# Routing of a tile split into four parts, spread over the next tile's step

**Profile.** One profiled execution on the slowest core, in us unless ns is written; L12 is line 12 of the kernel. 1 busy time (PEld: TensorE's weight loads), 2 busy tenths in 40 slices (PEclk: granted clock), 3 DMA queues, 4 the chain that ended last, 5 costly groups with the idle time before them and its releaser, 6 DMA issues. The chain is left out here.

```text
span 1157.0 us, 13480 instructions
## 1 busy us (share of the span) xinstructions
PE 984.0 (85%) x5387; PEld 552.3 (48%) x5387; DVE 429.2 (37%) x970; ACT 178.6 (15%) x378; POOL 231.8 (20%) x233
## 2 busy tenths in 40 slices
PE   7999999999788899888898986259999999994583
PEld 4666666655447456656565653223333333331231
DVE  0434332576002445566656744203211111110066
ACT  1222232011012101111011100011111111110012
POOL 1011110320015402231323112221211112101047
PEclk9999999999895789999999998569999999998787
DMA  6011110311608031130114033925999999995094
GB/s 261 19 37 37 37 37 19 73 37 45 176 20 296 0 91 44 40 119 10 46 37 155 10 109 115 385 59 199 387 415 420 411 408 394 392 387 220 0 336 164
DMA packets 61149, 186.52 MB, mean 161 GB/s; under 512 B 22920, under 2 KB 36264, under 8 KB 51528
## 3 DMA queue, kind: packets, MB, share of 16 engines
q1 hardware_dynamic: 34320, 157.20, 35.4%
q0 software_dynamic: 8208, 19.09, 4.4%
q10 hardware_dynamic: 18560, 9.38, 2.9%
HBM read 164.75 MB, written 30.01 MB: 168 GB/s over the span
## 5 line engine op out<-in xcount | busy, mean ns | idle before, releaser
L369 PE MATMUL pj<-xT,wblk 128*128 128x384 f32 (+1 forms) x960 | 299.9, 474 | 19.1 <-DMA xT<-in_xt_dram 8.4
L369 PEld LDWEIGHTS pj<-xT,wblk 128*128 128x128 f32 x960 | 183.2, 192 | 130.6 <-issue 16.6
L1710 PE MATMUL e<-space,xgT 128*32 128x512 f32 x1056 | 171.4, 595 | 7.0 <-issue 5.8
L1105 PE MATMUL b<-space 128*128 128x512 f32 x288 | 143.6, 645 | 16.9 <-DVE xt L1421 16.9
L1105 PEld LDWEIGHTS b<-space 128*128 128x128 f32 x288 | 56.2, 205 | 79.8 <-issue 61.1
L1710 PE MATMUL e<-space,acT 128*32 128x512 f32 x576 | 86.8, 592 | 0.7 <-ACT acT L1779 0.7
L1710 PE MATMUL e<-szT,acT 128*32 128x512 f32 x192 | 86.3, 592 | 0.0
L1710 PEld LDWEIGHTS e<-space,xgT 128*32 128x32 f32 x1056 | 46.4, 110 | 66.6 <-issue 61.3
L1823 DVE SCALAR_TENSOR_TENSOR ac<-sg,lst,e 128x256 f32<-128x256 f32 x24 | 11.5, 480 | 165.3 <-ACT sg L1775 165.3
L1710 PE MATMUL e<-qkvT,xgT 128*32 128x512 f32 x480 | 72.5, 606 | 0.0
L1658 POOL DMA_INDIRECT picked_dram<-yo,lst x24 | 24.1, 1004 | 229.8 <-PE e L1696 184.1
(11 more groups left out here) (313 smaller groups left out, 1155.5 us busy)
## 6 DMA issues: line engine op xcount, KB each, us to landing
space<-in_w_gate_up_dram SPq DMA_DIRECT2D x22, 2048.0 KB, 22.0
space<-in_w_down_dram SPq DMA_DIRECT2D x25, 1024.0 KB, 12.6
qkvT<-in_w_gate_up_dram SPq DMA_DIRECT2D x11, 2048.0 KB, 17.0
wblk<-in_wcol_dram SPq DMA_DIRECT2D x20, 512.0 KB, 3.4
szT<-in_w_down_dram SPq DMA_DIRECT2D x8, 1024.0 KB, 18.9
picked<-picked_dram SPq DMA_DIRECT2D x8, 1024.0 KB, 6.6
qkvT<-h_dram SPq DMA_DIRECT2D x9, 512.0 KB, 11.0
space<-in_w_out_dram SPq DMA_DIRECT2D x1, 4096.0 KB, 21.7
```

Source lines behind the costliest of these rows:

```text
L369: last = pe.matmul(pj[par][:, bank * 512:bank * 512 + m], wblk[par][:, k, :], xT[:, k, a:a + m], start=(k == 0), stop=(k == KT - 1))
L1105: last = pe.matmul(b[6 + half][:, :], src[:, kk, :], wout[:, k, half * 512:(half + 1) * 512], start=(k == H), stop=(k == H - 1))
L1710: last = pe.matmul(out[at, :], lhsT[:, at], theirs if j == GROUP - 1 else mine, start=start, stop=stop)
```

**Old kernel.**

- time, median of 3 (lowest to highest): 1154.92 us (1152.85 to 1159.08)
- profiled execution: time, span: 1158.83 us, 1157.0 us
- busy share: TensorE, VectorE, ScalarE, GpSimd: 85%, 37%, 15%, 20%
- 560 to 580 us: TensorE busy, VectorE busy, granted clock: 17.01 us, 14.14 us, 0.93
- 580 to 600 us: the same: 17.35 us, 10.49 us, 0.93
- 640 to 660 us: the same: 18.61 us, 13.36 us, 1.00

**Task.**

```python
mix = concat(A, B) @ w_out                       # A: gated delta rule, 4 heads; B: causal pooling
h = layer_norm(ALPHA * x + mix)
lg = h @ w_rg + b_rg                             # 4 groups
pg = softmax(lg); onehot_g = one_hot(argmax(lg), 4)
le = (h @ w_re + b_re).reshape(B, L, 4, 8)       # 8 experts in each group
le_sel = einsum('blge,blg->ble', le, onehot_g)
top_v, top_i = top_k(le_sel, 2)
wk = softmax(top_v) * sum(pg * onehot_g)
y = layer_norm(ALPHA * h + experts(h, top_i, wk))
```

**Modification.** Line by line: `choose` is cut into `choose_group`, `choose_experts` and `weights_of`. The place in the lists (`place`) was already a part of its own. For tile `r - 1`, `choose_group` now runs in the next tile's step behind the moments of the layer norm, `choose_experts` between the mask of `Y` and the update of the state (in the last step behind `normalise`), and `weights_of` right ahead of `place`. ScalarE's two exponentials (`weigh`) move from the end of the step to a place ahead of the next tile's copies of `hT`. So `take_mix` stands directly behind the addition that makes the logits. Arithmetic and the number of instructions stay the same.

```diff
--- before.py
+++ after.py
@@ -1275,6 +1275,13 @@
                     def flat(a):
                         return a[:, :, :].rearrange("p h d -> p (h d)")
 
+                    def weigh(r):
+
+                        e.wait_ge(top_ready, r + 1)
+                        act.activation(e4[:, :], logits[:, 0:G], ACT.Exp, bias=nmx[:, :]).then_inc(gexp_ready, 1)
+                        e.wait_ge(gap_ready, r + 1)
+                        act.activation(ex[:, :], dl[:, :], ACT.Exp).then_inc(ex_ready, 1)
+
                     def step(p, i, a, r):
                         if a == SAMPLE:
                             e.wait_ge(ks_raw, 1)
@@ -1304,6 +1311,8 @@
                             e.wait_ge(turned, p + 1)
                             wait(e, qsum1, p)
                             act.activation(sq[:, 1, :], b[4][:, :], ACT.Square).then_inc(sq_ready, 1)
+                        if r is not None and r >= 1:
+                            weigh(r - 1)
                         if r is not None:
                             if r == 0:
                                 e.wait_ge(state_out[1], 16)
@@ -1315,12 +1324,8 @@
                             e.wait_ge(h_turned2, r + 1)
                             act.activation(hT[:, H:, :].rearrange("p k t -> p (k t)"), b[0][:, :], ACT.Copy
                                            ).then_inc(hT_ready, 1)
-                        if r is not None:
-                            e.wait_ge(top_ready, r + 1)
-                            act.activation(e4[:, :], logits[:, 0:G], ACT.Exp, bias=nmx[:, :]).then_inc(gexp_ready, 1)
-                            e.wait_ge(gap_ready, r + 1)
-                            act.activation(ex[:, :], dl[:, :], ACT.Exp).then_inc(ex_ready, 1)
                     steps(step)
+                    weigh(LAST)
                     e.wait_ge(h_last, 16)
 
                 @block.vector
@@ -1369,7 +1374,7 @@
                         link(dve.tensor_reduce(sm[:, :], scratch, AX.X, ALU.max))
                         link(dve.tensor_scalar(onehot, scratch, sm[:, :], None, ALU.is_equal))
 
-                    def choose(r):
+                    def choose_group(r):
 
                         n = ORDER[r]
                         first_max(logits[:, 0:G], C("w4"), mx[:, :], g4[:, :], ohg[:, :])
@@ -1379,6 +1384,9 @@
                         le = logits[:, G:].rearrange("p (g n) -> p g n", n=EPG)
                         link(dve.tensor_tensor(lem[:, :, :], le, bc(ohg[:, :], EPG), ALU.mult))
                         link(dve.tensor_reduce(les[:, :], lem[:, :, :].rearrange("p g n -> p n g"), AX.X, ALU.add))
+
+                    def choose_experts(r):
+
                         first_max(les[:, :], C("w8"), m1[:, :], e8[:, :], oh1[:, :])
                         link(dve.scalar_tensor_tensor(out=les[:, :], in0=oh1[:, :], scalar=NEG, in1=les[:, :],
                                                       op0=ALU.mult, op1=ALU.add))
@@ -1391,6 +1399,10 @@
                         link(last)
                         dve.tensor_tensor(both[:, :], pick[0][r % 2][:, :], pick[1][r % 2][:, :], ALU.add
                                           ).then_inc(both_ready, 1)
+
+                    def weights_of(r):
+
+                        n = ORDER[r]
                         e.wait_ge(gexp_ready, r + 1)
                         link(dve.tensor_reduce(pg[:, :], e4[:, :], AX.X, ALU.add))
                         e.wait_ge(ex_ready, r + 1)
@@ -1476,6 +1488,8 @@
                             dve.tensor_tensor(spread(X), expand(xc, i), block_mask(), ALU.mult).then_inc(x_ready, 1)
                         if r is not None:
                             moments(r)
+                        if r is not None and r >= 1:
+                            choose_group(r - 1)
                         if whole_tile:
                             if a is not None:
                                 e.wait_ge(u_done, a + 1)
@@ -1491,6 +1505,8 @@
                             e.wait_ge(y32_done, i)
                             dve.tensor_tensor(Y[:, :, :], heads(b[0]), mid(C("m32"), H), ALU.mult
                                               ).then_inc(y32_ready, 1)
+                        if r is not None and 1 <= r < LAST:
+                            choose_experts(r - 1)
                         if a == SAMPLE:
                             split_values(0)
                         elif a is not None:
@@ -1512,6 +1528,8 @@
                                                      ).then_inc(osum_ready, 1)
                         if r is not None:
                             normalise(r)
+                        if r == LAST:
+                            choose_experts(r - 1)
                         if whole_tile:
                             e.wait_ge(p32_done, i)
                             dve.tensor_tensor(XT[:, :, :], XT[:, :, :], heads(b[2]), ALU.subtract
@@ -1559,14 +1577,17 @@
                             e.wait_ge(qsum1, p + 1)
                             dve.tensor_scalar(qeps[:, p, :], qsum[:, :], L2_EPS, HD * RMS_EPS, ALU.add, ALU.mult)
                         if r is not None:
+                            if r >= 1:
+                                weights_of(r - 1)
                             e.wait_ge(lg_done, r + 1)
-                            wait(e, gexp_ready, r)
                             if r >= 1:
                                 place(r - 1)
                             dve.tensor_tensor(logits[:, :], b[1][:, 0:G + NE], brt[:, :], ALU.add).then_inc(lg_ready, 1)
-                            e.wait_ge(lg_ready, r + 1)
-                            choose(r)
                     steps(step)
+                    e.wait_ge(lg_ready, NT)
+                    choose_group(LAST)
+                    choose_experts(LAST)
+                    weights_of(LAST)
                     e.wait_ge(fixed, 1)
                     place(LAST)
```

**Estimate beforehand.** The prediction took TensorE, working through its list with waits in each mixer step, to set the time. Bank wait 16.5 + clock 5 + last step 3 - late parts 1 = 23.5 us gained, so 1131.5 us, between 1120 and 1142 us.

**After the run.** The kernel now needs 2.3% less time.

The changed kernel takes 1130.28 us (median of four runs, 1128.24 to 1132.64); the kernel before took 1155.1 us beside it (1152.85 to 1159.08). The ratio is 0.9767, with a 95% interval of 0.9742 to 0.9792: 24.8 us, or 2.3%, are gone. The profiled executions have spans of 1157.0 and 1126.3 us. That is a larger difference than that of the medians, and part of it lies ahead of the change: the first logits of the mixer stage stand at 457.32 us in the trace of before and at 452.20 us in that of after, and nothing that the change moves comes earlier; another 2.4 us lie behind the stage.

A forecast was written before the change was run, and what follows sets the result against it.

The forecast's parts named there:

- Step one: Mixer stage, first output projection: the addition ends before TensorE wants the banks, so the whole 16.5 us wait goes.
- The step on the clock: Projection behind the wait for the banks: up to 1.7 us more back in a step; 5 us of about 10 counted.
- The step on the gaps: VectorE: group part 1.4 us meets a 2.35 us gap, experts' part 2.6 us one of 2.85; 1 us off for lateness.
- the last step: End of the mixer stage: residual starts 4.3 us sooner, gives back 1.4 us to the group part; 3 us gained.
- The way to the other side: Experts' part delays state update, normalisation, attention output 2.6 to 4 us in seven steps; 1166 us; slower by over 0.5%: 0.03.

**Why the prediction was right.**

The forecast was 1131.5 us, and the kernel took 1130.28 us. The main cause is that TensorE no longer waits for VectorE to empty the two banks of the output projection: this wait fell from 16.5 to 0.5 us in the six fullest steps. The second is that TensorE runs less of its work at a low clock: for the same matmuls in these steps it was busy for 181.2 us instead of 188.0 us. Both show in the traces, and experiments tell what they hung on. Ratios are times as a share of the kernel before beside them; the change's is 0.9767.

- Step one said that the routing, 6.3 us long in the step shown, kept VectorE from the addition though the projection had ended, and that the addition would now end before the banks are wanted. Right: it starts right behind its projection, and 16.0 of 16.5 us went. But 6.3 us was not the routing's own length. That was 4.7 us, and the other 1.6 us came from one instruction on eight elements in each partition, held at 1.77 instead of 0.17 us while GpSimd ran a product from SBUF; the prediction had seen it as slow and not asked why. With that product moved away and the routing left in one piece ahead of the addition, the kernel took 1142.55 us (ratio 0.9867). So about half of the gain (1.3% of 2.3%) could be had without touching the routing. The change gets it too, as in its steps, but for the last, the parts of the routing stand where no GpSimd instruction holds them: the same line took 0.17 us in all nine.

- The step on the clock said that up to 1.7 us come back in each step with a dip, and counted 5 us of about 10, because not every step has a dip and another wait stays. In size that was good: 6.8 us came back in the six steps and 1.2 us were lost in the step ahead of them. It is partly luck, for the 5 us were a discount and not a count of dips, and the reading had not foreseen where the dip went. Behind the first pause, the wait for the banks, the eight records of the projection fell from 5.40 to 3.60 us, but behind the second, ahead of the transposes and still 2.65 us long, transposes and products went from 1.09 and 1.06 to 1.97 and 1.81 us, in the same place of most steps. In the six steps five slow projections went, and slow stretches behind the second pause rose from one to three. So a steady step fell from 38.16 to 34.79 us, 3.4 us, and not by 2.99 + 1.7. With the second pause cut to 0.24 us (two GpSimd instructions exchanged) the step took 30.80 us at a granted clock of 1.00, and the kernel 1108.1 us (ratio 0.9565). The Trainium skill, "TensorE: Matmul & The Clock Gate", section "HAM oscillation — how this bites in real kernels", describes a clock that falls back in a pause between short bursts of matmuls, so that the next burst starts slow. The trace agrees in this step, with 5.40 us behind a pause of 2.99 us against 3.60 us without one; it does not show it behind every such pause (last section).

- The step on the gaps said that the group part (1.4 us) and the experts' part (2.6 us) fit the gaps of VectorE, up to a microsecond late, for 1 us in all. Right in size: one new wait of 0.7 us, and the mask of XT and the state update start with no idle time before them, so the fit is close. That it has to be cut up for this was shown by moving the addition alone and leaving the routing whole behind it: TensorE's wait for the banks went too, but 10.5 us of new waits came for what VectorE then made late (some 2.5 us of them again from instructions held beside GpSimd's product), and the kernel took 1154.34 us (ratio 0.9950). That the group part needn't have been moved was shown by putting it back in front of the addition: the same 198.6 us in six steps; the kernel took 1133.98 us (ratio 0.9798, its interval overlapping that of the change).

- The term that was mis-sized is the last step, forecast to give 3 us: it gave 1.4. The prediction took the addition to start 4.3 us sooner, from a routing of 6.3 us, and the group part, now ahead of the normalisation, to cost 1.4 us. The last step of before and of after, from the addition to the first matmul behind the copies of the transposed tile:

```profile
718.97 1.28 DVE L1421 SCALAR_TENSOR_TENSOR xt<-xt,b 128x512 f32<-128x512 f32 x2
727.26 1.97 PE L1097 MATMUL b<-cst,h 128*128 128x128 f32 x8 [11.03 <-POOL h L1074]
729.92 0.63 PE L1149 MATMUL b<-both,cst 128*128 128x32 f32 x2 [0.69 <-ACT hT L1316]
```

```profile
689.39 1.28 DVE L1433 SCALAR_TENSOR_TENSOR xt<-xt,b 128x512 f32<-128x512 f32 x2 [2.03 <-PE b L1105]
...
695.89 2.40 DVE L1372 SCALAR_TENSOR_TENSOR ge<-les,m,cst 128x8 f32<-128x8 f32 x1
695.93 2.34 POOL L1074 TENSOR_TENSOR h<-h,lnb 128x1024 f32<-128x1024 f32 x1 [2.96 <-DVE h L1462]
698.32 1.97 PE L1097 MATMUL b<-cst,h 128*128 128x128 f32 x8 [8.97 <-POOL h L1074]
...
700.10 0.20 ACT L1283 ACTIVATE ex<-dl 128x1 f32<-128x1 f32 x1 [6.50 <-DVE dl L1394]
...
700.50 0.60 ACT L1323 ACTIVATE hT<-b 128x512 f32<-128x512 f32 x1 [0.19 <-issue]
...
701.64 0.64 PE L1149 MATMUL b<-both,cst 128*128 128x32 f32 x2 [1.34 <-ACT hT L1325]
```

In the last step of before no instruction was held, and the addition started only 2.75 us after the end of the projection (718.97 against 716.22 us); it now starts 2.7 us sooner. The group part costs 0.6 us (from the addition to the transposes 8.29 us before, 8.93 after), for VectorE had stood idle 0.70 us there for GpSimd. And one held instruction is new: the experts' part meets GpSimd's addition of the bias. Its tiny instruction takes 2.40 us instead of 0.23 and ends with GpSimd's. ScalarE's second exponential waits for what follows it, and the copies of the transposed tile stand behind that exponential: the first starts 2.18 us after the transposes do, where before it was 1.15 us. The second copy had to wait for its own transposes before, so the matmuls behind both copies start 3.32 us after the transposes instead of 2.66: 0.7 us on the chain that ends the stage. 2.7 - 0.6 - 0.7 = 1.4 us. That the held instruction is what delays the copies was read from the trace, not tried by itself.

The terms as measured: waits 16.0, clock 6.8 less the 0.9 us by which the first stretch between two logits grew, last step 1.4: 16.0 + 6.8 - 0.9 + 1.4 = 23.3 us in the stage, of 24.8. The remaining 1.5 us are within the spread of the runs, and no trace places them. The way to the other side that the prediction named, a delay of the state update by the whole experts' part, did not come about: the update started 0.05 us after that part, without a new wait of TensorE behind it.

**What to carry to other kernels.**

Work that one engine does at the end of a step can hold a buffer that another engine wants at the start of the next: free the buffer first, and cut the work into pieces no longer than the gaps where nothing waits; moved in one piece it only moves the wait (0.5% instead of 2.3% here). Before long work is moved, look for single instructions in it that take many times their usual length and see what the other engine that reads SBUF runs then; in this kernel moving that one instruction brought 1.3% by itself. And where a pause of TensorE is taken away, look at the next pause: here the slow stretch behind the first turned up behind the second, and every full step ran at the full rate only when both were short.

**What was not expected of the hardware.**

- The same pause of TensorE can be followed by a low clock or not, and the low clock can begin some matmuls later. Two rows of the kernel after, behind the second pause:

```profile
475.53 1.09 PE L1097 MATMUL b<-cst,qkvT 128*128 128x128 f32 x8 [2.76 <-DVE space L1540]
476.46 1.83 PE L1112 MATMUL b<-space 128*128 128x128 f32 x8
```

  The eight transposes run at full rate, and the eight products behind them take 1.83 instead of 1.06 us. In the kernel after it was the same near 441 us, near 510, 545 and 613 us the transposes themselves were slow (1.57, 1.97 and 1.84 us), and only the pause near 580 us had no slow work behind it. In the kernel before, four pauses of some 2.65 us at this place (near 481, 519, 597 and 635 us) had none, near 446 us the transposes took 1.97 us, and near 557 us the slow work began behind them. The pauses of 2.98 to 3.17 us of the kernel before were all followed by a slow projection; with GpSimd's product moved, one of 3.18 us was not (3.70 us for eight records). So the length of the pause alone doesn't decide; what does was not settled.
- VectorE was the one held in the collision though its instruction shows the earlier start (572.74 against 573.40 us); it ended 0.04 us after GpSimd's. GpSimd's scatter, which ran from 531.34 us for 0.97 us across the same VectorE instruction in the kernel with the product moved, held nothing: 0.17 us.
